# Causal mask of a stick-breaking attention: from two bf16 products added to the scores on TensorE to two selects on GpSimd behind the sigmoids

### What is the reference?

```python
def stick_breaking_attention(q, k, v):
    B, T, H, Dh = q.shape          # T = 1024, H = 8, Dh = 64
    scale = Dh ** -0.5
    outs = []
    for i in range(T // Q_BLOCK):  # Q_BLOCK = 128
        q0 = i * Q_BLOCK
        kend = q0 + Q_BLOCK
        ...
        z = jnp.einsum('bqhd,bshd->bhqs', qb, kb).astype(jnp.float32) * scale
        t_idx = q0 + jnp.arange(Q_BLOCK)[:, None]
        s_idx = jnp.arange(kend)[None, :]
        strict = s_idx < t_idx
        log_beta = jax.nn.log_sigmoid(z)
        log_1mb = jnp.where(strict, jax.nn.log_sigmoid(-z), 0.0)
        tail = lax.cumsum(log_1mb, axis=3, reverse=True) - log_1mb
        a = jnp.where(strict, jnp.exp(log_beta + tail), 0.0)
        outs.append(jnp.einsum('bhqs,bshd->bqhd', a.astype(vb.dtype), vb))
    return jnp.concatenate(outs, axis=1)
```

### What was edited?

The two masking products per top step, their two constants, and the wait and copy that prepared one of them are gone. GpSimd now runs two in-place selects per top step, each over both heads' diagonal blocks (128 partitions x 256 elements, fp32): it puts 1 into `tails` after the first sigmoid and 0 into `beta` after the second. VectorE's scan of a top step waits for the first select, its multiplication for the second. GpSimd's loop over the `z_l` parts is interleaved with the selects.

```diff
@@ constants and semaphores
-        ident_b = const("ident_b", [P, P], bf16)
-        causal_neg = const("causal_neg", [P, P], bf16)
...
-        qk_done, c_done, beta_done, scanned, a_done = ...
+        qk_done, c_done, beta_done, masked_z, a_done = ...
...
+        TOPS = [sum(u["top"] for u in steps_z[:n + 1]) for n in range(NZ)]
@@ GpSimd
-            triangle(causal_neg, NEG, ALU.is_gt, 1)
...
-            for b in range(FILL_UNITS // 2):
+            def low_z(b):
                 pool.wait_ge(z_h_ready, b + 1)
                 nc.gpsimd.tensor_tensor(z_l[b % 2][:, :, :], z_raw[b % 2][:, :, :], z_h[b % 2][:, :, :].bitcast(fp32),
                                         SUB).then_inc(z_l_ready, 1)
+
+            def mask(n):
+                u = steps_z[n]
+                if not u["top"]:
+                    return
+                for ready, block, fill in ((c_done, tails[u["row"] % 2][:, :, T - P:T], 1.0),
+                                           (beta_done, beta[n % 3][:, :, u["w"] - P:u["w"]], 0.0)):
+                    pool.wait_ge(ready, n + 1)
+                    nc.gpsimd.affine_select(out=block, in_=block, compare_op=ALU.is_gt, fill=fill, base=0,
+                                            pattern=[[0, 2], [-1, P]], channel_multiplier=1).then_inc(masked_z, 1)
+
+            low_z(0)
+            for n in range(FILL_LAST + 1):
+                mask(n)
+                for b in range(1, FILL_UNITS // 2):
+                    if Z_SPLIT[b] == n:
+                        low_z(b)
...
             load_gv(0)
+            for n in range(FILL_LAST + 1, NZ):
+                mask(n)
             pool.wait_ge(qk_done, NZ)
@@ TensorE, scores(n)
-                if u["top"]:
-                    for h in range(2):
-                        last = mm(z[h][:, u["w"] - P:u["w"]], ident_b[:, :], causal_neg[:, :], start=False, stop=True,
-                                  skip_group_check=True)
                 last.then_inc(qk_done, 1)
@@ VectorE, step n
-                    dve.wait_ge(c_done, n + 1)
+                    if u["top"]:
+                        dve.wait_ge(masked_z, 2 * TOPS[n] - 1)
+                    else:
+                        dve.wait_ge(c_done, n + 1)
                     for h in range(2):
                         part = row[:, h, c0:c1][:, ::-1]
                         last = V.tensor_tensor_scan(out=part, data0=part, data1=part,
                                                     initial=1.0 if u["top"] else row[:, h, c1:c1 + 1], op0=MUL, op1=ALU.min)
-                    last.then_inc(scanned, 1)
-                    dve.wait_ge(scanned, n + 1)
-                    dve.wait_ge(beta_done, n + 1)
+                    link(last)
+                    if u["top"]:
+                        dve.wait_ge(masked_z, 2 * TOPS[n])
+                    else:
+                        dve.wait_ge(beta_done, n + 1)
                     V.tensor_tensor(beta[n % 3][:, :, 0:u["w"]], beta[n % 3][:, :, 0:u["w"]], row[:, :, c0 + 1:c1 + 1],
                                     MUL).then_inc(a_done, 1)
```

More of the change, by code:

```diff
@@ L267, in hybrid_block_kernel @@
                                                               sem("g_decay"), sem("g_exp"), sem("g_kdec"))
-        qk_done, c_done, beta_done, scanned, a_done = sem("qk_done"), sem("c_done"), sem("beta_done"), sem("scanned"), sem("a_done")
+        qk_done, c_done, beta_done, masked_z, a_done = sem("qk_done"), sem("c_done"), sem("beta_done"), sem("masked_z"), sem("a_done")
         a_turned_sb, prob_ready, pv_done = sem("a_turned_sb"), sem("prob_ready"), sem("pv_done")
@@ L550, in link @@
                 pool.wait_ge(psmall, chain[0])
-            for tile, value in ((ident, 0.0), (causal_neg, 0.0), (suffix, 0.0), (chunk_sel, 0.0), (head_ones, 0.0), (before, 1.0),
+            for tile, value in ((ident, 0.0), (suffix, 0.0), (chunk_sel, 0.0), (head_ones, 0.0), (before, 1.0),
                                 (ones_b, 1.0), (eps_col, EPS)):
@@ L969, in _ @@
             GLA_EARLY = {NZ - 4: lambda: keys_values(0, 0), NZ - 3: lambda: keys_values(0, 1), NZ + 1: lambda: read_states(0)}
-            pe.wait_ge(fixed, 2)
             for n in range(NZ + 3):
@@ L1629, in _ @@
             dve.wait_ge(fixed, 1)
-            V.tensor_copy(ident_b[:, :], ident[:, :]).then_inc(fixed, 1)
             link(V.tensor_tensor(slot_rank[:, :], slot_rank[:, :], ident[:, :], MUL))
```

### What does the profiler show before the change?

How to read it: one execution, slowest core, us unless ns; L and a number is a source line. 1 busy time by engine, 2 the same in 40 slices (tenths; PEclk the granted TensorE clock), 3 DMA queues, 4 the chain that set the end, 5 groups by cost and what they waited for, 6 DMA issues and landing times.

```text
span 1192.0 us, 17171 instructions
## 1 busy us (share of the span) xinstructions
PE 1150.3 (97%) x6148; PEld 918.7 (77%) x6148; DVE 850.5 (71%) x967; ACT 741.5 (62%) x906; POOL 292.4 (25%) x253
## 2 busy tenths in 40 slices
PE   5999999999999989999989999999999999999997
PEld 4898787876666656777878788888888887888886
DVE  6721212257656797777677998898898898898894
ACT  5532322266655694343457788878878877878873
POOL 3300000000100002242342343443443433332312
PEclk9999999999999999999979999999999999999999
DMA  8146443010100132566779899999999999999992
GB/s 273 46 162 231 139 177 122 1 54 19 36 10 19 61 134 98 190 235 230 274 251 390 321 384 402 394 381 377 395 377 390 390 383 353 402 372 381 392 379 48
DMA packets 71028, 288.16 MB, mean 242 GB/s; under 512 B 16224, under 2 KB 23409, under 8 KB 46402
## 3 DMA queue, kind: packets, MB, share of 16 engines
q1 hardware_dynamic: 51538, 238.30, 52.0%
q0 software_dynamic: 14064, 30.31, 8.9%
q10 hardware_dynamic: 5376, 18.88, 4.0%
HBM read 248.82 MB, written 54.80 MB: 255 GB/s over the span
## 4 chain that ended last, share of the span: by engine, by line
PE 55%; DVE 2%; DMA 2%; issue 1%; ACT 0%; POOL 0%; ACTq 0%; POOLq 0%; DVEq 0%
PE banks L768 16%; PE banks L770 16%; PE banks L769 16%; PE banks L1114 2%; PE banks L1147 1%; PE banks L1018 1%; DVE ew_l L1628 1%; DMA raw<-in_expert_w_up 1%; DMA rows_dram<-v_row,dest 1%; PE banks L948 1%; PE banks L961 1%; DMA xb<-rows_dram 0%; PE banks L1009 0%; PE banks L928 0%; PE banks L998 0%
## 5 line engine op out<-in xcount | busy, mean ns | idle before, releaser
L1628 DVE TENSOR_TENSOR ew_l<-raw,ew_h 128x2048 fp32r<-128x2048 f32 x192 | 430.5, 2282 | 0.0
L1452 ACT ACTIVATE ew_h<-raw 128x2048 fp32r<-128x2048 f32 x192 | 365.0, 1920 | 57.8 <-PE banks L770 46.8
L768 PE MATMUL banks<-ew_h,xb_h 128*128 128x512 f32 x520 | 206.5, 397 | 3.0 <-issue 1.6
L770 PE MATMUL banks<-ew_h,xb_l 128*128 128x512 f32 x520 | 203.5, 391 | 0.0
L769 PE MATMUL banks<-ew_l,xb_h 128*128 128x512 f32 x520 | 203.2, 391 | 0.0
L1752 DVE TENSOR_TENSOR_SCAN tails<-tails 128x512 f32<-128x512 f32 (+3 forms) x96 | 95.5, 1035 | 50.6 <-ACT tails L1416 50.6
L768 PE MATMUL banks<-win_h,u_h 128*128 128x512 f32 (+1 forms) x320 | 122.8, 384 | 2.8 <-DVE u_l L1628 2.5
L769 PE MATMUL banks<-win_l,u_h 128*128 128x512 f32 (+1 forms) x320 | 119.0, 372 | 0.0
L770 PE MATMUL banks<-win_h,u_l 128*128 128x512 f32 (+1 forms) x320 | 118.9, 371 | 0.0
L768 PEld LDWEIGHTS banks<-ew_h,xb_h 128*128 128x128 f32 x520 | 98.5, 189 | 23.3 <-issue 3.2
L770 PEld LDWEIGHTS banks<-ew_h,xb_l 128*128 128x128 f32 x520 | 98.0, 189 | 21.0
(11 more groups left out here) (257 smaller groups left out, 1937.6 us busy)
## 6 DMA issues: line engine op xcount, KB each, us to landing
raw<-in_expert_w_gate SPq DMA_DIRECT2D x64, 1024.0 KB, 7.5
raw<-in_expert_w_down SPq DMA_DIRECT2D x64, 1024.0 KB, 7.1
raw<-in_expert_w_up SPq DMA_DIRECT2D x64, 1024.0 KB, 10.0
rows_dram<-zero_rows ACTq DMA_DIRECT2D x8, 2048.0 KB, 7.3
win_raw<-in_w_in SPq DMA_DIRECT2D x16, 512.0 KB, 4.8
x_in<-in_x SPq DMA_DIRECT2D x8, 512.0 KB, 9.3
raw<-in_w_out SPq DMA_DIRECT2D x4, 1024.0 KB, 5.1
h_row<-in_x SPq DMA_DIRECT2D x8, 512.0 KB, 7.3
```

What stands on the lines that cost most here:

```text
L768: mm(ps, lh, rh, start=start, stop=False)
L770: return mm(ps, ll, rh, start=False, stop=stop)
L1452: A(ew_h[slot % SPLIT][:, :], raw[raw_slot][:, :], ACT.Copy).then_inc(ew_h_ready, 1)
L1628: return V.tensor_tensor(dst, src, high.bitcast(fp32), SUB)
```

### What were the times without the change?

| | us |
|---|---|
| median of 3 runs | 1193.61 (1192.92 to 1194.06) |
| profiled execution: its own time | 1193.76 |
| profiled execution: span | 1192.0 |
| TensorE busy | 1150.3 (97%) |
| VectorE busy | 850.5 (71%) |
| ScalarE busy | 741.5 (62%) |
| GpSimd busy | 292.4 (25%) |
| attention steps, first score mask to last scan | 245 to 448 |
| TensorE and VectorE busy from 260 to 280 (of 20) | 20.00 and 13.50 |
| TensorE and VectorE busy from 340 to 360 (of 20) | 17.19 and 13.10 |
| TensorE and VectorE busy from 380 to 400 (of 20) | 20.00 and 15.73 |
| TensorE and VectorE busy from 420 to 440 (of 20) | 16.19 and 19.86 |

### Faster or slower?

Run time went up by 0.63%.

The changed kernel takes 1201.31 us (median of 6 runs, 1200.36 to 1204.58) against 1193.84 us for the kernel before beside it (6 runs): ratio 1.0063, 95% interval 1.0047 to 1.0079. It is slower by 7.5 us. Its profiled execution took 1200.7 us, with a span of 1198.9 us.

A forecast was written before the change was run, and what follows sets the result against it. TensorE was taken to bound the attention steps up to about 415 us, then VectorE to 448 us. The terms -2.3 + 1 + 1 + 3 made about +2.7 us: 1196.2 us, range 1191.3 to 1199.5.

The forecast's parts named there:

- the chain it named first: Sigmoid, select, scan, multiplication, gate: grows by some 0.3 us and ends three waits of TensorE, about +1 us.
- VectorE's last stretch: About 415 to 448 us, VectorE the bound: four top steps, eight selects holding it up, up to +3.5 us, 3 summed.
- The products removed: Two short TensorE products gone per top step, about 0.09 us back in some 25 gapless steps: about -2.3 us.
- The gate chain: Sigmoid to gate: select of 0.5 us, ScalarE 0.2 us earlier, so 0.3 us longer before three TensorE waits: about +1 us.
- scans held up in it: In the gate chain, selects that block VectorE, each taking 0.5 us from it: about +1 us in all.
- GpSimd and VectorE excluding each other: If selects block VectorE, each takes 0.5 us: about +1 us in the gate chain, up to +3.5 us in the last stretch.

### Why was the prediction too low?

The forecast was slower by about 2.7 us, 1196.2 us (on the time before, 1193.61 us, the sum gives 1196.3) with a range up to 1199.5; measured were 1201.3 us against 1193.8, a loss of 7.5 us. The direction was right, and so was the chain it named first. The sizes of two terms were wrong, one too small and one too large, and two terms were missing. That the forecast came no lower is in part luck: it held 3 us for VectorE's last stretch, where 1.1 us came.

**Main cause.** GpSimd's select on the first sigmoid stands in front of VectorE's scan, and the scan, its multiplication and the gate multiplication stand in that order in front of TensorE's next projection unit. In the traces the scan starts 1.61 us after its sigmoid instead of 1.06, so TensorE waits longer for the gate: 9.8 us in six waits instead of 6.1 us in three. Stretches at TensorE's lower clock behind such waits come on top. With only this select added to the kernel before, products kept, the kernel took 1202.12 us against 1193.23 us beside it. With the gate multiplication moved ahead of the scan in both kernels, so that the select is out of the gate's way, products and selects took 1188.64 and 1189.54 us: 0.9 us is left of the 7.5, within the spread of the runs.

**The products removed, forecast -2.3 us.** Right. Without any mask the scores of step 39 (of 48, counted from 0; about where TensorE stops being the bound) come 4.18 us earlier, of which 1.7 us is a slow clock stretch that run does not have and 0.4 us shorter gate waits; 2.1 us are the products.

**The gate chain, forecast about +1 us, and +1 us more for scans held up in it.** Mis-sized; this is the step that failed. The prediction took 0.5 us for the select less 0.2 us for an earlier sigmoid, so 0.3 us for each of three waits. Each grew by 0.59 us (1.95 to 2.54, 2.81 to 3.40, 1.31 to 1.90). The parts are known one by one: the select on the first sigmoid alone lengthened each by 0.55 us, 0.41 us of it the select and the rest hand-over to and from GpSimd; the select on the second alone by 0.17 us; and taking the products away, with no select, shortened each by some 0.12 us and not 0.2. The sigmoid does start 0.21 us earlier (1.17 instead of 1.38 us behind the scores), but without the products TensorE is also done, and waiting, earlier. And the prediction counted only waits that were already there. Three gates that had just arrived in time before now came late, by 0.78, 0.63 and 0.56 us. Together the gate waits grew by 3.7 us, where +2 us were forecast with the share for held-up scans.

**The clock, not forecast.** Behind a gate wait TensorE ran for a while at the lower level, 1.2 GHz (granted clock 0.50); each such stretch cost 1.7 us, by its slices. Up to 411 us the kernel before has one such stretch and the changed one two, so +1.7 us. The Trainium skill, TensorE: Matmul & The Clock Gate, "Part 1: The HAM clock gate", says that the throttled clock is what an idle TensorE falls back to and that activity releases it; the trace agrees, as each stretch in the attention follows a wait. It does not follow every one: a wait of 2.81 us had none in the kernel before, and one of 1.95 us had. So how many stretches a run gets is partly luck, and two traces do not settle their share. The timed runs say more. Their mean granted clock is 0.991 in 13 runs of the kernel before and 0.987 in the six of the changed one; one minus the clock, times the run's time, averages 10.8 and 15.4 us. As an estimate from these numbers the clock has up to 4.6 us of the loss; it can be less, since a slow clock costs nothing while TensorE waits. With the gate multiplication moved ahead the same figure is 8.7 us with the products and 10.4 us with the selects: a gap of 1.7 us instead of 4.6, so most of the clock's share came by way of the gates as well.

**The first steps, not forecast.** With short rows TensorE transposes the weights of a step soon after they are made. It waited 0.59 and 0.86 us for them, which it did not before, and the scores of step 4 came 1.4 us later. The first wait is the longer way through the selects. The second has a subtraction on GpSimd in it (a low part for TensorE's second job): the scans in front of it started 0.85 us later than before, met the subtraction and took 2.91 us instead of 0.73. In the run with the gate moved and the selects kept, these waits are the same: 0.59 and 0.86 us.

**GpSimd and VectorE excluding each other, forecast +4 us.** The mechanism is real, the size was wrong. The price was taken from a 2.39 us subtraction on GpSimd that was already running when the scans came, and so made them wait. The select on the second sigmoid comes while a scan runs; then mainly GpSimd waits (1.03 us instead of 0.41), and two scans lose only 0.16 us, or 0.5 us over three gate waits where +1 us was forecast. With only that select added the kernel took 1195.13 us, ratio 1.0015 (1.0001 to 1.0030). In the last stretch, where 3 us were forecast, the shift grew from 4.96 to 6.07 us, by 1.1; how much of that is held-up scans and how much the slow clock stretch there was not separated. The old order, a subtraction running first, did cost time in the second of the early waits. The Trainium skill, SBUF — State Buffer, "Who interferes with whom", says that issue order decides who blocks. The trace agrees: in the early steps the subtraction was in the way of the scans (2.91 us instead of 0.73), later the scan of the select (1.03 us instead of 0.41).

Ledger at the scores of step 39: gates +3.7, clock +1.7, first steps +1.6, products -2.0 (what remains of the measured shift), sum +5.0; measured +4.96. It sums up by its making, but the run without any mask gives 2.1 us for the products on its own. The last stretch adds 1.1 us, and 0.9 us more appears behind the attention (profiled executions 1193.76 and 1200.70 us), whose cause stays open; it is not the clock, whose slow stretches behind 465 us cost 7.8 and 7.9 us.

### What carries over to other kernels?

Work moved to an idle engine is free only if it stands beside the chain, not in it: add its whole hand-over to every wait that the chain ends, and list the waits that have almost no slack, not only those that the profile shows. Here 0.08 us per masked step was saved on the busiest engine, and about 0.6 us was added to a chain at whose end that engine waited six times. Look also at what the helper already has in its queue: a select stood behind a 2.38 us subtraction here. When a consumer in another engine's in-order queue waits for something that it does not need (here the gate behind scan and multiplication), moving it ahead can pay where the change did not: the kernel with the products took 1188.64 us with that move, against 1192.80 us beside it without (ratio 0.9962, 0.9945 to 0.9979).

### What did the runs show of the hardware?

- A select on GpSimd, in place, fp32: 0.41 us for 128x256, 0.29 us for 128x128; with two semaphore hand-overs the 0.41 us one delays its consumer by 0.55 us.
- GpSimd and VectorE exclude each other in both directions. A subtraction that runs first stops the scans (two scans of 512 took 3.33 us instead of 2.33); a select that starts inside a scan is stretched, to 1.03 us where it began 0.83 us before the scan's end and to 0.48 us where it began 0.29 us before it, and costs the pair of scans 0.16 us both times.
- A wait of TensorE can be followed by a stretch at 1.2 GHz, which cost 1.7 us, three times the 0.59 us by which the wait itself had grown. In the traces before and after, waits of 1.90, 1.95 and 3.40 us for a gate had one behind them, and waits of 1.31, 2.54 and 2.81 us had none. In the run with only the select on `beta`, whose three gate waits were 2.12, 2.98 and 1.48 us, a stretch began inside the second wait and comes to 3.4 us by its slices, part of which passed while TensorE waited.
